# Convolution and token shift moved into the projection's loop, two modulation vectors moved to the end of the second layer's scan

### Which function is being tuned?

```
proj = h @ w_in
aq, ak, av, ao, agate, pb = columns of proj
qk = silu(centred_dwconv(concat(aq, ak), a_conv_w, a_conv_b))   # 3 taps along the tokens
k  = k * 128 ** -0.5
...
ya = head_norm(mlstm(q, k, v, gates)) * sigmoid(ao)
pb = pb + b_mu * (0.5 * (prev + next) - pb)                      # token shift, branch B
yb = rwkv7(pb)
...
m  = silu(cvec) @ mod_w + mod_b                                  # 6 vectors of 1024 per layer
x  = x + g1 * mixer(rms_norm(x) * (1 + sc1) + sh1)
x  = x + g2 * swiglu(rms_norm(x) * (1 + sc2) + sh2)
```

### Which lines change?

The stage `stage_conv` is gone. In `stage_even_in` the units come in another order (q and k, branch B, gates, then v and o). ACT empties a unit, drains, and counts it in `ei_taken`; DVE, after the low part of unit n, convolves tile n-2 or shifts it, and ACT takes the silu of tile n-1 after the high part of unit n+2. The sigmoid of o is taken as its four units are emptied; the scale of k goes into the copy of the turned keys (ACT) and into the product of the scores (DVE, now with two multiplications). The borders are set to zero after the first two low parts instead of ahead of them. The two modulation vectors of the old stage are made in the last group of the scan: 2 fetches' matmuls behind steps 0 to 3, 3 behind steps 7 and 8, 2 behind step 9. Every other stage makes as many vectors as before.

```diff
 def stage_even_in(h, qk, vo, pb, gates):
...
+            for n in range(NU):
+                evac(n)
+                if n + 2 < NU:
+                    high(n + 2)
+                if 0 < n < 9:
+                    silu(n - 1)
...
+                if n < 23:
+                    act.drain().then_inc(ev_s, 1)
...
+            low(0)
+            low_of_rhs(dve, h, narrow_high, narrow_low, hh_s, hl_s)
+            low(1)
             for buf in (qk, pb):
                 for c in (slice(0, 1), slice(LATN + 1, LATN + 2), slice(PCTX.stop, PAD)):
                     lv.done(V.memset(buf[:, :, c], 0.0))
...
+            for n in range(2, NU):
+                low(n)
+                if n - 2 < 8:
+                    convolve(n - 2)
+                elif n - 2 < 23:
+                    shift(n - 2)
...
-    def stage_conv(qk, vo, pb):
...
-        fetches, make, row, turn, add = mod_share(2, bank[:, 3, 0:256], bank[:, 2, 0:256])
...
 stage_mlstm
-                V.tensor_tensor(ee[n % 3][:, :, :], ee[n % 3][:, :, :], hb(bank[:, 2, :]), ALU.mult).then_inc(p_s, 1)
+                V.scalar_tensor_tensor(ee[n % 3][:, :, :], ee[n % 3][:, :, :], P ** -0.5, hb(bank[:, 2, :]),
+                                       ALU.mult, ALU.mult).then_inc(p_s, 1)
...
 stage_ssd
+        mod_fetches, make, row, mturn, madd = mod_share(2, bank[:, 0, 0:256], bank[:, 2, 0:256], pieces(raw[:, 0, 0:256]))
...
             group((None, 7))
+            mod_fetches(sp)
             sp.wait_ge(unit_done, u0 + 48 + 4)
             sp.wait_ge(kept_s, 16)
             sp.dma_start(x[:, :, :], x_kept).then_inc(kept_s, 16)
...
+                    if not more and n in (4, 9):
+                        row(act, n // 9)
...
+                    if not more:
+                        make(pe, (2, 2, 2, 2, 0, 0, 0, 3, 3, 2)[n])
+                        if n in (5, 9):
+                            mturn(pe, n // 9)
...
+                    if not more and n in (6, 9):
+                        madd(dve, n // 9)
```

More of the change, by code:

```diff
@@ L550, in fetches @@
             q = u0 // 4
-            for n, c0 in loops:
+            for n, c0 in ((2, 0), (3, B0), (None, last), (2, 2 * AH * P)):
+                if n is None:
+                    for s, c in enumerate(c0):
+                        fetch(sp, s, q, w[:, :, c:c + P], KD, P)
+                    q += 1
+                    continue
                 with sp.Fori(0, n) as i:
@@ L569, in act, with high @@
         def act(act):
[L570 to L593, removed]
+            def high(n):
+                act.wait_ge(w_ready[n % 4], (u0 // 4 + n // 4) * 16 + 16)
+                act.wait_ge(unit_done, u0 + 4 + n - 1)
+                high_of(n % 4, 2 + n % 2).then_inc(wh_s, 1)
             def to_padded(dst, src):
-                dst = dst.rearrange("p o t -> p (o t)") if len(dst.shape) == 3 else dst
                 for s, b, c, t in parts:
@@ L599, in to_padded @@
                 return ins
[L601 to L621, removed]
-                for c in (slice(0, 1), slice(LATN + 1, LATN + 2), slice(PCTX.stop, PAD)):
-                    lv.done(V.memset(buf[:, :, c], 0.0))
-            lv.done(V.memset(pb[64:128, 14, :], 0.0))
[L625 to L641, removed]
-    def stage_conv(qk, vo, pb):
-        cv_s, si_s, g_s = sem("convolved"), sem("silu_done"), sem("scaled_k")
-        tmp = take(4, PAD)
-        mu = take(2, 16)
-        fetches, make, row, turn, add = mod_share(2, bank[:, 3, 0:256], bank[:, 2, 0:256])
[L650 to L656, removed]
+            def evac(n):
+                unit_wait(act, u0 // 4 + n // 4, n % 4)
+                src, free = twin[n % 2], psum_free[n % 2]
+                if n < 8:
+                    to_padded(qk[:, n, :], src).then_inc(free, 1)
+                elif n < 22:
+                    to_padded(pb[:, n - 8, :], src).then_inc(free, 1)
+                elif n == 22:
+                    to_padded(pb[0:64, 14, :], src[0:64]).then_inc(free, 1)
+                elif n == 23:
+                    A.activation(halves2(gates[0:16, :]), src[0:16], ACT.Copy).then_inc(free, 1)
+                else:
+                    A.activation(halves2(vo[:, n - 24, :]), src, ACT.Copy if n < 28 else ACT.Sigmoid).then_inc(free, 1)
+                if n < 23:
+                    act.drain().then_inc(ev_s, 1)
@@ L659, in act, with low, shift @@
                 A.activation(qk[:, k, PCTX], tmp[:, k % 2, PCTX], ACT.Silu).then_inc(si_s, 1)
[L661 to L666, removed]
-        def dve(dve):
[L669 to L676, removed]
+            high(0)
+            high_of_rhs(h, narrow_high, hh_s)
+            high(1)
+            for n in range(NU):
[4 more added lines that the diff above has]
+                    silu(n - 1)
+        def dve(dve):
+            def low(n):
+                dve.wait_ge(wh_s, n + 1)
+                low_of(n % 4, 2 + n % 2).then_inc(wl_s, 1)
+            def shift(n):
+                dve.wait_ge(ev_s, n + 1)
+                k = n - 8
                 t = tmp[:, 2 + k % 2, 1:643]
```

40 lines of the change are left out of this document (28 added, 12 removed).

### What did one profiled run look like?

One profiled execution on the slowest core, in us unless ns is written; L12 is line 12 of the kernel. 1 busy time (PEld: TensorE's weight loads), 2 busy tenths in 40 slices (PEclk: granted clock), 3 DMA queues, 4 the chain that ended last, 5 costly groups with the idle time before them and its releaser, 6 DMA issues.

```text
span 2861.6 us, 51583 instructions
## 1 busy us (share of the span) xinstructions
PE 2416.5 (84%) x21320; PEld 2229.7 (78%) x21320; DVE 1312.7 (46%) x2292; ACT 900.3 (31%) x1697; POOL 0.2 (0%) x4
## 2 busy tenths in 40 slices
PE   3899579639997588999998599999984969999996
PEld 2899357328886288999998498888874969999996
DVE  2311654276555533222422568878797142222424
ACT  1322222313332114222311355666654132222311
POOL 0000000000000000000000000000000000000000
PEclk7999778559999698999999799999996979999998
DMA  6222424310001221222222233333340212222221
GB/s 206 59 73 73 145 68 157 114 41 7 3 3 37 87 59 53 77 76 73 63 74 80 64 96 96 99 98 97 104 129 19 67 37 77 77 73 73 67 69 57
DMA packets 319431, 216.74 MB, mean 76 GB/s; under 512 B 11641, under 2 KB 304903, under 8 KB 318855
## 3 DMA queue, kind: packets, MB, share of 16 engines
q1 hardware_dynamic: 260944, 179.66, 20.9%
q10 hardware_dynamic: 58294, 34.41, 4.0%
HBM read 205.74 MB, written 8.29 MB: 75 GB/s over the span
## 4 chain that ended last, share of the span: by engine, by line
PE 76%; DVE 17%; ACT 2%; issue 2%; DMA 1%; DVEq 1%; ACTq 1%; SPq 0%
PE bank L273 47%; PE bank L2068 10%; PE bank L1303 2%; DVE rstd L514 1%; DMA ring<-in_mod_w_dram 1%; PE bank L2103 1%; PE bank L414 1%; DVE arena L1516 1%; ACT arena L493 1%; PE bank L1388 1%; PE bank L2107 1%; DVE ring_low L2157 1%; PE bank L1204 1%; PE bank L1406 1%; DVE arena L1518 1%
## 5 line engine op out<-in xcount | busy, mean ns | idle before, releaser
L273 PE MATMUL bank<-narrow_high,w_split 128*128 128x320 f32 x4096 | 774.5, 311 | 43.0 <-DVE narrow_low L291 40.7
L273 PEld LDWEIGHTS bank<-narrow_high,w_split 128*128 128x128 f32 x4096 | 648.7, 189 | 44.3 <-issue 41.7
L281 DVE TENSOR_TENSOR w_split<-ring,w_split 128x1024 fp32r<-128x1024 f32 (+1 forms) x192 | 230.0, 1203 | 550.0 <-ACT w_split L278 541.1
L273 PE MATMUL bank<-narrow_low,w_split 128*128 128x320 f32 x2048 | 469.8, 311 | 0.0
L278 ACT ACTIVATE w_split<-ring 128x1024 fp32r<-128x1024 f32 (+1 forms) x192 | 199.7, 1042 | 734.2 <-PE bank L273 357.8
L273 PE MATMUL bank<-wide_high,w_split 128*128 128x320 f32 x1920 | 369.1, 314 | 37.7 <-DVE wide_low L291 25.2
L273 PEld LDWEIGHTS bank<-narrow_low,w_split 128*128 128x128 f32 x2048 | 345.6, 189 | 0.0
L273 PEld LDWEIGHTS bank<-wide_high,w_split 128*128 128x128 f32 x1920 | 308.5, 192 | 39.8 <-issue 34.5
L273 PE MATMUL bank<-wide_low,w_split 128*128 128x320 f32 x960 | 222.6, 314 | 0.0
L2068 PE MATMUL bank<-x_high,pair_high 128*128 128x320 f32 x768 | 185.1, 322 | 28.8 <-DVE ring_low L2157 28.7
L1724 DVE TENSOR_TENSOR arena<-arena,bank 128x640 f32 (+1 forms) x44 | 36.1, 821 | 360.4 <-PE bank L273 360.4
(11 more groups left out here) (356 smaller groups left out, 2934.5 us busy)
## 6 DMA issues: line engine op xcount, KB each, us to landing
ring<-in_mod_w_dram SPq DMA_DIRECT2D x96, 512.0 KB, 4.8
ring<-in_ffn_w_in_dram SPq DMA_DIRECT2D x88, 512.0 KB, 3.7
ring<-in_od_w_in_dram SPq DMA_DIRECT2D x48, 512.0 KB, 4.0
arena<-cumulative_decays ACTq DMA_DIRECT2D x80, 256.0 KB, 3.5
ring<-in_ev_w_in_dram SPq DMA_DIRECT2D x32, 512.0 KB, 3.8
ring<-in_ffn_w_out_dram SPq DMA_DIRECT2D x32, 512.0 KB, 3.7
ring<-in_od_w_out_dram SPq DMA_DIRECT2D x16, 512.0 KB, 3.9
ring<-in_ffn_w_out_dram SPq DMA_DIRECT2D x16, 384.0 KB, 3.3
```

The costliest lines, as they stand in the source:

```text
L273: mm = E.matmul(twin[pr][:, b, :], w_split[:, ws, w, k, :], r(k)[:, b * HT:(b + 1) * HT], start=st and n == 0, stop=en and n == 2)
L281: return V.tensor_tensor(w_split[:, ws, 1, 0:kt], ring[:, s, 0:kt], w_split[:, ws, 0, 0:kt].bitcast(F32), ALU.subtract)
```

### How long did it take before?

| | |
|---|---|
| median of 3 runs | 2865.51 us (2863.68 to 2869.29) |
| profiled execution, its time | 2863.38 us |
| its span, first to last instruction | 2861.6 us |
| busy: PE, DVE, ACT | 84%, 46%, 31% |
| mean granted TensorE clock | 0.905 of full speed |

### What was predicted before the run?

PE was taken to bound the projection, DVE the convolution stage and the scan's last group; 2863.38 - 57.45 + 0.4 + 9.5 = 2815.8 us profiled, median about 2818, range 2806 to 2829.

### Did it help?

Change in run time: -1.6%.

The changed kernel takes 2817.69 us (median of 4 runs, 2811.01 to 2826.12) against 2864.6 for the kernel before in the same comparison: ratio 0.9836, 95% interval 0.9805 to 0.9867, 47 us less. The profiled execution took 2814.72 us.

What follows compares the result with a forecast made beforehand.

Steps and rivals of the forecast that it cites:

- the stage that is gone: Convolution stage behind the first projection: its removal lets the next stage come at once, 57.45 us saved.
- the tail: End of the scan's last group: late fetches and the residual make DVE's last wait end 9.5 us later, range +6.8 to +10.9.
- The cover: First projection: added DVE and ACT work hides behind PE's 7.11 us unit, 3.2 to 3.8 us to spare, cost 0.
- Case C: Rival, first projection: DVE's and ACT's work lengthens each unit, slower than before from 1.5 us a unit; chance 0.03.
- The borders: Start of the projection: borders no longer ahead of the first low part, at most half a microsecond gained, counted 0.
- The second multiplication: Scores' product in the next stage, ten times: bounds 0 and 0.7 us, taken as +0.4.
- The clock: Scan's last group, steps 7 and 8: granted clock 0.50, so tail +9.5; at full clock +7.9.
- The Trainium skill's 358 GB/s for one core: Queue at the scan's end: by this rate 4.2 MB take 11.7 us, changing the sum by +0.5; 416 GB/s disagrees.
- about 2157 minus 48: Sign in the scan's last group: the time at which SP issues the residual, behind 16 modulation fetches.
- Case A: Rival, scan's end: the residual lands while DVE still works, the whole 57 us are gained, 2808 us; chance 0.08.

Runs made afterwards that it cites:

- e5: Changed kernel with three, then six needless DVE additions per convolved or shifted tile in the projection: 2816.34 us with three, 2855.06 us with six.
- e6: Changed kernel with two fetches' matmuls behind each of steps 0 to 7, none behind 8 and 9, second vector's accumulator in another bank: 2810.21 us.
- e7: Changed kernel with both vectors made in the norm behind the scan, fetches behind the residual held until step 7 is done: 2807.48 and 2809.78 us.
- e2: Kernel before, convolution stage kept, with only the two modulation vectors moved beside the scan's last group: 2873.47 us, ratio 1.0024.

### Why was the prediction right?

The median was 2818 forecast and 2817.69 measured; 2815.8 stood against the profiled execution's 2814.72. That the median agrees within 0.3 us is luck: the four runs lie between 2811 and 2826, and the later timings gave 2818.88 and 2821.04. The two large terms, the stage that is gone and the tail, are right each by itself.

- **The stage that is gone, -57.45:** the next stage starts 57.11 sooner, with a projection that began 0.65 later and took 0.32 less. 57.11 + 0.65 - 0.32 = 57.44, so the term is right. The lead of 57.85 up to the last group says less, since two more executions of the changed kernel come to that gate product at 2068.84 and 2069.81, not at 2065.91.
- **The cover, 0:** right, and by its own numbers: 3.2 to 3.6 us of DVE's wait are left where 3.2 to 3.8 were forecast, and the two e5 runs found the edge between 2.5 and 5.1 us of added work. The drain itself shows as 0.17 us, but it puts the high part 0.30 later (1.00 against 0.70), and that is covered too. Case C is excluded for this load.
- **The borders, 0:** a third of a microsecond short, within the half that it allowed. PE's piece started 81.08 - 77.44 = 3.64 us behind the start of ACT's first rounding before and starts 81.73 - 78.44 = 3.29 us behind it now. Before, that rounding had ended at 78.50, and DVE's first low part started behind the borders, at 78.97: the rounding was not the only bound.
- **The second multiplication, +0.4:** mis-sized. From the bank, 128 x 512 took 0.69 us as L1015 now and 0.69 as L1036 before (a tensor_tensor at 400.00 us); the surcharge of 0.07 was read from an instruction on other operands. That is the median of all ten, before and now, so the term is 0. The lead even grew by 0.74 from that stage to the scan; with executions up to 3.9 us apart there, no run tells what of it.
- **The tail, +9.5:** 9.43 in this execution, 8.1 to 11.0 in the others with this scan end, so the match to a tenth is luck; the range of 6.8 to 10.9 fits them nearly. With the shift, the forecast had slots free from 2096.05, the second vector through at about 2108.2, and the residual landed at 2110.65; measured were 2095.72, 2107.70 and 2110.56. From the first late fetch's issue to the residual's landing is 14.84 us; less 3.4 that leaves 11.4 where 11.2 was taken from two rates.
- **The clock, the reason for 9.5 and not 7.9:** wrong in its detail. The clock was full up to step 7 (1.00 from 2080 to 2092, where the earlier trace rows had 0.50 at the same steps) and fell only within it (0.79 from 2092 to 2100), so step 7's products ended half a microsecond sooner than forecast, and its three makes took 2.20 us, not 2.73. The slots still came free at nearly the forecast time, and the size survived by that; the forecast's own sum at the full clock was +7.9.
- **The Trainium skill's 358 GB/s for one core, as cited in the prediction:** the trace disagrees with it as a ceiling, with 420 GB/s from 2100 to 2108. The Trainium skill's other page fits: "HBM Reference", section Specifications (TRN2), has about 425 GB/s for a core that streams alone; this program runs on one core.
- **What the profile would show:** DVE's 3 us of waits ahead of the low parts, the sixteen fetches and then the residual, and 3.06 us from the end of the gate product to the norm are all there. The issue time "about 2157 minus 48" took the wrong shift: ahead of the tail it is 57.85, and 2098.86 is 2156.7 with that. Case A (tail free) does happen, nearly, once the residual is issued early, as e6 shows at 2088.49.

What the prediction did not see is that the tail was no price of the work itself but of its place: with the makes spread (e6) or in the norm (e7) the same vectors cost 1.0 us or nothing there. That the vectors' half alone makes the kernel slower (e2) lies in its sum, which gives that half +9.5 and no gain.

### What carries over to other kernels?

Work that is moved beside a stage is hidden only while its buffers keep turning: look for the steps in which no slot comes free, since the fetches held up there come due together at the stage's end and hold up whatever stands behind them on that queue. Before moving a prefetch, look at the loads on the other queues that share the DMA engines with it; here one wait that held fetches back until the loads were through was worth 3 us of the group. A cover like "3.84 of 7.11 us per unit" is tested with added instructions: one run inside it and one past it show its edge.

### What did the runs show of the hardware?

Equal bytes on one queue delayed another queue's loads by unequal amounts: beside 4.39 MB in 4288 packets the decays (256 KB each) took at most 9.6 us, beside 4.41 MB in 705 packets up to 12.7, and beside the residual and modulation weights together up to 15.8. The Trainium skill ("DMA: Bandwidth & Descriptors", section Queues, rings and completion order) says that each engine takes turns between queues packet by packet; larger packets on one queue, if the profile's packets are the ones meant, would then leave the other a smaller share of the time. The runs agree with that, but none changed the packets' size alone, so it is not shown. A rival stands beside it untested: SP issued the four fetches of few packets in 2.1 us and the four of many in 13.1, so the same bytes also came closer together.
